# Nine weight buffers for the experts, an unrolled expert round, and norm rows on another queue

### What does this kernel compute?

```python
def reference(...):
    x = first_block(...)             # adaLN half FFNs, HGRN2 and Hyena mixers
    return second_block(x, ...)

def second_block(x, ...):
    h = layer_norm(x, ln_in_g, ln_in_b)
    for i in range(2):
        mix = hybrid_mixer(h, ...)   # SSD, RWKV-7 and gated linear attention, then w_out
        h = layer_norm(DEEPNORM_ALPHA * h + mix, ln1_g[i], ln1_b[i])
        ffn = hierarchical_moe(h, ...)
        h = layer_norm(DEEPNORM_ALPHA * h + ffn, ln2_g[i], ln2_b[i])
    return h

def hierarchical_moe(x, w_rg, b_rg, w_re, b_re, w_gate, w_up, w_down):
    ...
    g_prob = jax.nn.softmax((xt @ w_rg + b_rg).astype(F32), axis=-1)   # 4 groups
    g_w, g_idx = lax.top_k(g_prob, 1)
    ...                                                                # 8 experts per group, top 2
    gate = g_w * e_w
    expert_id = g_idx * EXPERTS_PER_GROUP + e_local
    y = grouped_expert_mlp(xt, expert_id, gate, w_gate, w_up, w_down)
    ...
    # for each chosen expert e: y += gate * (silu(x @ w_gate[e]) * (x @ w_up[e])) @ w_down[e]
```

### What was edited?

- The expert ring has nine buffers in the first round over the experts (`SLOTS + EXTRA_SLOTS`). Further rounds, which run only where an expert has more than 64 tokens, keep six. The mixers' buffers are given back before the expert stage to make room; `sg` and `hs` move into `arena`.
- The first nine matrices are all asked for in the output projection's stage: seven at once, the eighth and ninth when the two buffers of `w_out` are used. The routing asks for none.
- The first round's eight batches are written out on every engine in place of a loop.
- The norm's rows are asked for on ScalarE's queue in place of SyncE's.
- The zeroing of `LR` by GpSimd is done in each layer, ahead of the load into it.

```diff
--- before.py
+++ after.py
@@ -32,8 +32,9 @@
 LEVELS = 7
 STAGE_SEMAPHORES = 160
 SLOTS = 4
-EXTRA_SLOTS = 2
+EXTRA_SLOTS = 5
 EXPERT_LANDED = STAGE_SEMAPHORES - SLOTS - EXTRA_SLOTS
+LOOP_SLOTS = 6
 LOG_FLOOR = 2.0 ** -63
 
 
@@ -1150,9 +1151,6 @@
 
             @block.sync
             def _(sp):
-                sp.dma_start(g[:], g_row.partition_broadcast(P)).then_inc(rows_in, 16)
-                sp.dma_start(b[:], b_row.partition_broadcast(P)).then_inc(rows_in, 16)
-                sp.wait_ge(rows_in, 32)
                 if out is not None:
                     for a in range(TT):
                         sp.wait_ge(x_ready, a + 1)
@@ -1196,6 +1194,8 @@
 
             @block.scalar
             def _(act):
+                act.dma_start(g[:], g_row.partition_broadcast(P)).then_inc(rows_in, 16)
+                act.dma_start(b[:], b_row.partition_broadcast(P)).then_inc(rows_in, 16)
                 act.wait_ge(var_ready, 1)
                 act.activation(sd[:], sd[:], ACT.Sqrt).then_inc(sd_ready, 1)
                 for a in range(TT):
@@ -1554,8 +1554,8 @@
     VL, RB, LR, WA2 = S["VL"], S["RB"], S["LR"], S["WA2"]
     with ExitStack() as ctx:
         rows = ctx.enter_context(nc.sbuf_tensor("rows2", [VL_ROWS, P], F32))
-        vec_in, vec_turned, vec_out, tile_ready, act_out, dve_out, dve_step, *mixer_sems = semaphores(
-            ctx, nc, "w2_vec_in w2_vec_turned w2_vec_out w2_tile_ready w2_act_out w2_dve_out w2_dve_step "
+        vec_in, lr_zero, vec_turned, vec_out, tile_ready, act_out, dve_out, dve_step, *mixer_sems = semaphores(
+            ctx, nc, "w2_vec_in w2_lr_zero w2_vec_turned w2_vec_out w2_tile_ready w2_act_out w2_dve_out w2_dve_step "
             + " ".join([f"sd_{s}" for s in SsdMixer.SEMAPHORES.split()] + [f"gl_{s}" for s in GlaMixer.SEMAPHORES.split()]))
         step = Chain(nc.vector, dve_step)
         ssd_sems = len(SsdMixer.SEMAPHORES.split())
@@ -1571,6 +1571,10 @@
         bank = lambda i: i % 6 if i < OWN else 7 - (i - OWN) % 2
         layer = lambda name: t[name + "_2"][bass.ds(l, 1)]
         with nc.Block() as block:
+
+            @block.gpsimd
+            def _(pool):
+                pool.memset(LR[:], 0.0).then_inc(lr_zero, 1)
 
             def copied(eng, i):
                 mine = flat[i][1] in BY_ACT
@@ -1599,6 +1603,7 @@
                                  (RB_DSKIP, "ssd_d")):
                     src = layer(name).rearrange("a n -> (a n)")
                     sp.dma_start(RB[:, at:at + src.shape[0]], src.partition_broadcast(P)).then_inc(vec_in, 16)
+                sp.wait_ge(lr_zero, 1)
                 for i, (name, a, b) in enumerate((("rwkv_w2", 0, 32), ("rwkv_a2", 32, 64), ("rwkv_g2", 64, 128))):
                     sp.dma_start(LR[a:b, i, :], layer(name).rearrange("a r n -> (a r) n")).then_inc(vec_in, 16)
                 sp.dma_start(WA2[:], layer("gla_w_a2").rearrange("a r n -> (a r) n")).then_inc(vec_in, 16)
@@ -2034,8 +2039,10 @@
 
             @block.sync
             def _(sp):
-                for j in range(4):
-                    load_expert_chunk(sp, S, l, 0, j)
+                for j in range(SLOTS + EXTRA_SLOTS):
+                    if j >= EXTRA_SLOTS + 2:
+                        sp.wait_ge(ring.used, C2_WOUT + j - EXTRA_SLOTS - 1)
+                    load_expert_chunk(sp, S, l, 0, j, SLOTS + EXTRA_SLOTS)
 
             @block.tensor
             def _(pe):
@@ -2082,11 +2089,6 @@
         logits, group_diff, group_exp, pair_diff, pair_exp, chosen_ready, ranked, dve_step = semaphores(
             ctx, nc, "rt_logits rt_group_diff rt_group_exp rt_pair_diff rt_pair_exp rt_chosen_ready rt_ranked rt_dve_step")
         block = ctx.enter_context(nc.Block())
-
-        @block.sync
-        def _(sp):
-            for j in (4, 5):
-                load_expert_chunk(sp, S, l, 0, j)
 
         @block.tensor
         def _(pe):
@@ -2215,21 +2217,26 @@
     return 2 * (j // 6) + j % 2, (j % 6) // 2
 
 
-def expert_slot(S, j):
-
-    j %= SLOTS + EXTRA_SLOTS
-    return S["weights"][:, (1, 2, None, None, 3, 0)[j], :] if j not in (2, 3) else S["more"][:, j - 2, :]
-
-
-def expert_view(S, j, a, b):
-    return expert_slot(S, j).rearrange("p (a b) -> p a b", a=a)
-
-
-def load_expert_chunk(sp, S, l, i, j):
+def expert_slot(S, n, slots):
+
+    n %= slots
+    if n < 2:
+        return S["weights"][:, 1 + n, :]
+    if n < 2 + EXTRA_SLOTS:
+        return S["more"][:, n - 2, :]
+    return S["weights"][:, (3, 0)[n - 2 - EXTRA_SLOTS], :]
+
+
+def expert_view(S, n, slots, a, b):
+    return expert_slot(S, n, slots).rearrange("p (a b) -> p a b", a=a)
+
+
+def load_expert_chunk(sp, S, l, i, j, slots):
 
     e, part = chunk_of(j)
-    sp.dma_start(expert_slot(S, j), expert_chunk(S["t"], l * N_EXP + EPB * i + e, part)).then_inc(
-        S["expert_landed"][j % (SLOTS + EXTRA_SLOTS)], 16)
+    n = CPB * i + j if slots > LOOP_SLOTS else j
+    sp.dma_start(expert_slot(S, n, slots), expert_chunk(S["t"], l * N_EXP + EPB * i + e, part)).then_inc(
+        S["expert_landed"][n % slots], 16)
 
 
 def expert_round(nc, S, l, first):
@@ -2239,11 +2246,12 @@
     ye = S["YT"]
     with ExitStack() as ctx:
         sb = lambda n, s: ctx.enter_context(nc.sbuf_tensor(f"ex_{int(first)}_{n}", s, F32))
-        NS = SLOTS + EXTRA_SLOTS
+        NS = SLOTS + EXTRA_SLOTS if first else LOOP_SLOTS
+        at = lambda i, j: CPB * i + j if first else j
         sel = sb("sel", [P, TT, EPB, CAP])
         selg = sb("selg", [P, TT, EPB, CAP])
         GT = sb("GT", [P, PAIRS, T])
-        sg, hs = sb("sg", [P, E_FF]), sb("hs", [P, E_FF])
+        sg, hs = S["sg"], S["hs"]
         hT = sb("hT", [P, 4, P])
         (used, sel_ready, selg_ready, gathered, xc_low_ready, xc_high_ready, gt_turned, gt_ready, silu_ready, h_ready,
          turned, ht_ready, ye_low_ready, ye_high_ready, dve_step) = semaphores(
@@ -2254,24 +2262,35 @@
         block = ctx.enter_context(nc.Block())
         bank_pair = lambda b: ps[:, b:b + 2, :].rearrange("p a (k c) -> p (a k) c", c=EPB * CAP)
 
-        view = lambda j, a, b: expert_view(S, j, a, b)
+        def each_batch(eng, start, body):
+            if first:
+                for i in range(start, NB):
+                    body(i)
+            else:
+                with eng.Fori(start, NB) as i:
+                    body(i)
 
         @block.sync
         def _(sp):
+            def refill_slots(i):
+                for j in range(CPB):
+                    sp.wait_ge(used, CPB * i + (j - NS + 1))
+                    load_expert_chunk(sp, S, l, i, j, NS)
+
             for j in range(CPB):
                 if j >= NS:
                     sp.wait_ge(used, j - NS + 1)
                 if j >= NS or not first:
-                    load_expert_chunk(sp, S, l, 0, j)
-            with sp.Fori(1, NB) as i:
-                for j in range(CPB):
-                    sp.wait_ge(used, CPB * i + (j - NS + 1))
-                    load_expert_chunk(sp, S, l, i, j)
+                    load_expert_chunk(sp, S, l, 0, j, NS)
+            each_batch(sp, 1, refill_slots)
 
         @block.tensor
         def _(pe):
             def arrived(i, j):
-                pe.wait_ge(landed[j % NS], (16 * CPB // NS) * i + 16 * (j // NS + 1))
+                if first:
+                    pe.wait_ge(landed[at(i, j) % NS], 16 * (at(i, j) // NS + 1))
+                else:
+                    pe.wait_ge(landed[j % NS], (16 * CPB // NS) * i + 16 * (j // NS + 1))
 
             def gather(i):
                 pe.wait_ge(sel_ready, i + 1)
@@ -2286,7 +2305,7 @@
             def expert_products(i, p, part):
                 j = 6 * p + 2 * part
                 a, b = (DT, CH)
-                w = [view(j + h, a, b) for h in range(2)]
+                w = [expert_view(S, at(i, j + h), NS, a, b) for h in range(2)]
                 for h in range(2):
                     arrived(i, j + h)
                 for k in range(DT):
@@ -2311,7 +2330,7 @@
 
             def down(i, p):
                 j = 6 * p + 4
-                w = [view(j + h, 4, D) for h in range(2)]
+                w = [expert_view(S, at(i, j + h), NS, 4, D) for h in range(2)]
                 for h in range(2):
                     arrived(i, j + h)
                 pe.wait_ge(gt_ready, PAIRS * i + p + 1)
@@ -2338,7 +2357,7 @@
                         pe.matmul(ps[:, 2 * a + half, :], GT[:, p, a * P:(a + 1) * P], ye[:, p, half * CH:(half + 1) * CH],
                                   start=False, stop=False, skip_group_check=True)
 
-            with pe.Fori(0, NB) as i:
+            def batch(i):
                 gather(i)
                 for p in range(PAIRS):
                     if p == 0:
@@ -2354,9 +2373,11 @@
                     down(i, p)
                 scatter(i, PAIRS - 1)
 
+            each_batch(pe, 0, batch)
+
         @block.scalar
         def _(act):
-            with act.Fori(0, NB) as i:
+            def batch(i):
                 act.wait_ge(gathered, 2 * i + 1)
```

(26 more changed lines are left out.)

### Where does the old version spend its time?

The page is one execution under the profiler, slowest core; times in us unless marked ns, Lnnn a source line. Parts: engine busy times, 40 slices in busy tenths (PEclk is TensorE's granted clock), DMA queues, the critical chain, the costliest instruction groups (busy, mean ns, idle before and its releaser), DMA issues. The chain is left out here.

```text
span 3087.4 us, 31912 instructions
## 1 busy us (share of the span) xinstructions
PE 2548.6 (83%) x12833; PEld 1742.5 (56%) x12833; DVE 1033.4 (33%) x2117; ACT 622.1 (20%) x1017; POOL 50.3 (2%) x134
## 2 busy tenths in 40 slices
PE   5969999698474889789576999999696759999996
PEld 2348888498462789668464344444385734444442
DVE  2233345335655256525633111111246531111112
ACT  0142234344220055411101111111111001111111
POOL 0000000000420000000000000000000000000000
PEclk7989999899686999889787999999797979999998
DMA  9822232135001335151022999999420046999994
GB/s 339 290 95 89 75 121 84 59 132 201 4 1 41 109 137 184 38 172 54 1 109 91 405 404 404 395 388 405 161 103 1 1 177 276 380 402 404 404 404 202
DMA packets 131099, 597.76 MB, mean 194 GB/s; under 512 B 11676, under 2 KB 24294, under 8 KB 105702
## 3 DMA queue, kind: packets, MB, share of 16 engines
q1 hardware_dynamic: 130694, 594.06, 48.7%
q10 hardware_dynamic: 288, 2.10, 0.2%
HBM read 592.98 MB, written 3.15 MB: 193 GB/s over the span
## 5 line engine op out<-in xcount | busy, mean ns | idle before, releaser
L124 DVE TENSOR_TENSOR n_w_low<-weights,n_w_high 128x512 fp32r<-128x512 f32 (+1 forms) x376 | 250.3, 669 | 394.1 <-ACT n_w_high L118 393.9
L137 PE MATMUL ps<-n_NH,n_w_high 128*128 128x256 f32 (+1 forms) x1056 | 345.5, 327 | 32.9 <-DVE n_w_low L124 32.9
L137 PE MATMUL ps<-n_NL,n_w_high 128*128 128x256 f32 (+1 forms) x1056 | 345.1, 327 | 0.0
L137 PE MATMUL ps<-n_NH,n_w_low 128*128 128x256 f32 (+1 forms) x1056 | 344.9, 327 | 0.0
L118 ACT ACTIVATE n_w_high<-weights 128x512 fp32r<-128x512 f32 (+1 forms) x376 | 230.1, 615 | 417.5 <-PE ps L137 412.1
L2322 PE MATMUL ps<-weights,ex_hT 128*64 128x512 f32 x1024 | 226.8, 595 | 24.9 <-ACT ex_hT L2368 24.9
L137 PEld LDWEIGHTS ps<-n_NH,n_w_high 128*128 128x128 f32 x1056 | 202.6, 192 | 50.4 <-DVE n_w_low L124 34.1
L2297 PE MATMUL ps<-weights,XT 128*64 128x512 f32 x1024 | 226.8, 596 | 0.0
L2297 PE MATMUL ps<-more,XT 128*64 128x512 f32 x1024 | 226.0, 594 | 0.0
L137 PEld LDWEIGHTS ps<-n_NH,n_w_low 128*128 128x128 f32 x1056 | 202.5, 192 | 16.6
L137 PEld LDWEIGHTS ps<-n_NL,n_w_high 128*128 128x128 f32 x1056 | 202.6, 192 | 16.4
(11 more groups left out here) (518 smaller groups left out, 3314.2 us busy)
## 6 DMA issues: line engine op xcount, KB each, us to landing
weights<-in_moe_w_gate SPq DMA_DIRECT2D x64, 2048.0 KB, 12.5
more<-in_moe_w_up SPq DMA_DIRECT2D x64, 2048.0 KB, 15.4
weights<-in_moe_w_down SPq DMA_DIRECT2D x64, 2048.0 KB, 14.2
weights<-in_w_in SPq DMA_DIRECT2D x20, 2048.0 KB, 8.0
weights<-in_mod_w SPq DMA_DIRECT2D x18, 2048.0 KB, 15.6
weights<-in_ffn_w_gate SPq DMA_DIRECT2D x10, 2048.0 KB, 7.8
weights<-in_ffn_w_up SPq DMA_DIRECT2D x10, 2048.0 KB, 7.8
weights<-in_ffn_w_down SPq DMA_DIRECT2D x8, 2048.0 KB, 7.8
```

Source lines behind the costliest of these rows:

```text
L124: dve.tensor_tensor(low, self.source(q), high.bitcast(F32), ALU.subtract).then_inc(self.low_ready, 1)
L137: ins = pe.matmul(out, a, b, start=(first and i == 0), stop=(last and i == 2))
```

### What were the times without the change?

| | us |
|---|---|
| time, median of 3 runs | 3086.62 (3080.91 to 3087.16) |
| profiled execution, its own time | 3089.65 |
| span of its trace | 3087.4 |
| TensorE (PE) busy | 2548.6 (83%) |
| VectorE (DVE) busy | 1033.4 (33%) |
| ScalarE (ACT) busy | 622.1 (20%) |
| weights read from HBM | 592.98 MB, 193 GB/s over the span |

### What happened to the run time?

New time over old: 1.0065, so slower.

The changed kernel took 3104.16 us (median of 9 runs, 3092.8 to 3112.62) against 3085.79 us for the kernel before (9 runs). The ratio is 1.0065, with a 95% interval of 1.0049 to 1.0081: slower by 0.65%. The profiled execution took 3103.81 us; its span was 3101.6 us, 14.2 us above that of the trace before.

The account below looks back on a forecast made before the run. The prediction took TensorE, not the weights, to set the pace in the expert stage. Buffers and written-out batches counted 0 us, norm l1 9 us: 3086.6 + 9 = about 3095.5 us; predicted 3095 us, 80% range 3083 to 3106.

Parts of the forecast that it names:

- three more buffers hide nothing: Expert stage: TensorE waits for no DMA, so three more buffers hold weights that nobody waits for; 0 us.
- writing out the batches is free: Expert batches: writing them out removes no gap that TensorE shows and adds instructions to fetch; 0 us, tail on the slow side.
- the rows collide with the weights in norm `l1`: Start of norm l1: its rows share the DMA with the last early weights; 4.5 us a layer, 9 us in both.
- a queue of its own could shield the rows, the rival: Norms: rows overtake the weights, and written-out batches shorten handshakes between engines; about 3083 us; chance of faster 0.14.
- norm `l2` gains at most 0.72 us: Norm l2, rows on ScalarE's queue: gains at most its 0.72 us of wait.
- the sum: Whole kernel: 3086.6 us plus 9 us for norm l1 in both layers, about 3095.5 us.
- the zeroing of `LR` is off the path: Zeroing of LR: claimed to be off the path, with no time of its own in the sum.

### Why was the prediction right in direction and short in size?

**The main cause.** The change made the kernel slower by 0.65% (18.4 us between the medians, 3085.79 and 3104.16 us), in the main because the gain and bias rows of norm `l1` now travel while nine expert matrices of 2.1 MB fill the DMA engines. VectorE waited 9.1 us for them in each layer, where it had not waited at all. The norm's first part, up to the scaling, went from 5.84 and 5.85 us to 14.79 and 15.08 us, 18.2 us in both layers. With nothing else altered than that these rows were asked for ahead of the weights, on SyncE's queue, the wait was gone and the kernel took 3083.72 us, a ratio of 1.0007 (0.9992 to 1.0023) to the kernel before. With five of the nine matrices kept back until the routing the wait was gone too, and the ratio was 0.9988 (0.9975 to 1.0001).

**That three more buffers hide nothing: right.** The prediction gave them 0 us, since TensorE waited for no DMA in the expert stage. After the change it still waits for none. With nine buffers and the rows out of the weights' way, by either of the two means just named, no gain showed that the measurement resolves (ratios 1.0007 and 0.9988). A batch is set by TensorE, 63.15 to 63.18 us before and 63.24 to 63.25 us after.

**That writing out the batches is free: right.** Alone it gave 0.9999 (0.9985 to 1.0013). The trace of the changed kernel shows some 0.07 us more for each further batch, about 1.0 us over the run, below what the timing resolves.

**That the rows collide with the weights in norm `l1`: right, but mis-sized.** The prediction took 4.5 us a layer, between 2.5 us for an equal share of the engines and 8 us for rows that pass the weights only slowly. Measured: 8.98 us of wait in the first layer and 9.27 us in the second. The step that failed is this term, a middle between two branches of which only the slow one came about: the rows had no equal share of the bytes. While both had work, from 1633 to 1641 us, 181 packets of the rows moved beside 180 of the weights, 0.68 MB beside 2.69 MB, since a packet of the rows was 4 KB and most of the weights' 16 KB. At a fifth of the bytes the 1.05 MB of the rows need some 4.2 MB of weights to go by (an estimate from these counts). When the first packets of the rows moved, at 1632, 3.3 MB of weights were left. So the rows could only end as the weights ended, 14.3 us after the request. The Trainium skill, "DMA: Bandwidth & Descriptors", section "Queues, rings and completion order", says that each DMA engine takes turns between its queues by packets. The trace agrees, in that the two queues moved 181 and 180 packets.

**That a queue of its own could shield the rows, the rival: wrong.** With the rows back on SyncE's queue, behind the weights, the time was 3103.76 us, the same as on ScalarE's, and the scaling of norm `l1` began 49.9 and 50.3 us after the start of the output projection, against 50.1 and 50.3 us. Nor did writing out the batches shorten the waits between engines, which this rival had counted on too. The same page of the Trainium skill, section "Issuing engines are not separate DMA queues", says that requests of all engines end up on the same 16 DMA engines; these two runs agree.

**That norm `l2` gains at most 0.72 us: right.** Its first part fell from 6.53 and 6.28 us to 5.85 us.

**What the sum left out.** It held the wait alone. In the two traces the norm's 18.2 us are joined by 1.0 us at the end of the output projection (the barrier comes behind a request that is issued only when TensorE has used the last buffer of `w_out`) and by 1.0 us in the batches; 5.8 us less are taken by the start of the experts, where the granted clock rose sooner, and 1.1 us less by `l2`. That is 13.3 us. The remaining 0.9 us to the 14.2 us between the spans is the sum of differences in both directions that the change does not explain: -2.5 us up to the first norm of the second block, -1.8 us in the first layer's mixers, +1.9 us in the output projection (granted clock 0.95 in place of 1.00 in the first layer), +3.6 us in the second layer's mixers (in 20 us of uninterrupted products the clock was 0.83 in place of 1.00), -0.3 us at the end. The medians differ by 4.2 us more than the spans, because the traced execution of the kernel before was 3.86 us above its median and that of the changed kernel 0.35 us below. So it is chance that the 18.2 us of the wait and the 18.4 us of the medians are so near to each other. The predicted 3095 us was 9 us low, and the wait was 9 us larger than predicted; that these two agree is in part luck as well, as the sum had neither the clock nor the small terms.

**That the zeroing of `LR` is off the path: right.** With it in place and the rows asked for ahead, the second layer's mixers took 286.3 us, against 286.4 us in the kernel before.

### What carries over to other kernels?

A larger ring can help only where the consumer waits for its loads; here it did not wait, and three more buffers brought nothing that the measurement resolves. Look for such a wait in the stage before room is spent on it. Loads asked for early are not free even when nobody waits for them: the small data asked for behind them came late, on either of the two queues. A queue of its own gave the small transfer equal turns but not equal bytes, as its packets were a quarter of the size. Ask for small late-needed data (here two rows of 4 KB, spread to 1 MB) before the bulk, or keep the bulk back until the small transfer is through.

### What did the runs show of the hardware that was not expected?

- Two queues with work at the same time moved the same number of packets (181 and 180 in 8 us), though these differed in size: 4 KB packets got 0.68 MB while 16 KB packets got 2.69 MB.
- A transfer of 1.05 MB took 5.8 us from request to use on idle DMA engines in a norm `l2` that waited for it (in norm `l1` of the kernel before it was in place after at most 5.3 us), 8.8 us with one matrix of 2.1 MB in flight, and 14.3 us with about two of them still to land (4.64 MB of weights moved between 1629 and 1645 us).
- The queue of the request, SyncE's behind the weights or ScalarE's beside them, made no difference to the landing: 49.9 and 50.3 us after the start of the output projection on the one, 50.1 and 50.3 us on the other.
- After a pause of TensorE that was 9 us longer the clock rose sooner: the eight zeroing matmuls took 5.34 us with a granted clock of 0.77 in their stretch, against 6.76 us and 0.65, and the first gather and products ran at 1.00 against 0.91. All four layers with the longer pause, with the rows on either queue, had this fast start. But two of the eight layers with the pause at its old length had it too (5.39 us with the rows asked for ahead, 5.63 us with the batches only written out, each in the second layer), and neither of the two with a pause 3.5 us longer (6.35 and 6.54 us). The weights' transfers during the routing do not decide it either: the kernel with the rows ahead has none and started slowly in its first layer (6.48 us). What decides it stays open.
- Instruction fetch for the written-out batches (107 packets in place of 79 on its queue) left no wait of TensorE that the trace of the expert stage shows.
